# Reordering the first iteration of a pipelined attention stage: vector work, page sums and value-page loads

## The chip, the cores and the metric

The kernel runs on one core of one Trainium2 chip. The metric is the device time of one launch in microseconds (us); lower is better.

## The reference, cut to what matters

One layer of a hybrid decoder reads 1024 prompt rows and 8 sample rows (one new token each, 4096 tokens of paged cache behind it). One of its four head groups is stick-breaking attention: no softmax, each query takes from the keys behind it what the nearer keys have left.

```python
def block(inp):
    qi, pi = inp
    z = jnp.einsum('bqhd,bshd->bhqs', qi, kf) * Dh ** -0.5 + bias
    mask = kpos[None, :] < pi[:, None]
    l1mb = jnp.where(mask, jax.nn.log_sigmoid(-z), 0.0)
    after = lax.cumsum(l1mb, axis=3, reverse=True) - l1mb
    A = jnp.where(mask, jnp.exp(jax.nn.log_sigmoid(z) + after), 0.0)
    return jnp.einsum('bhqs,bshd->bqhd', A, vf)
...
k_past = cache_sb_k[l][page_table].reshape(DB, past, SB_HEADS, SB_DIM)
v_past = cache_sb_v[l][page_table].reshape(DB, past, SB_HEADS, SB_DIM)
```

The same function runs for the prompt (1024 queries, 1024 keys, 8 heads of 64) and for each of the 8 samples (one query, 32 pages of 128 keys). The projections of the prompt rows, `h @ w_in` (1032 rows, 1024 deep), feed it.

## The kernel before, in words

The function `stick_breaking_prompt` is one block of the program, about 400 us long, with a barrier before and after it. It does three things at once in GT = 4 iterations `i`, each of NU = 12 pieces `u` (the running number is `g = 12 i + u`):

- The prompt's attention for heads 2i and 2i+1. A piece is 128 queries by up to 512 keys. For each of the two heads TensorE (PE) makes scores, ScalarE (ACT) takes `keep = sigmoid(-z)` and `A = sigmoid(z)`, VectorE (DVE) scans `keep` from right to left into `left` (L946, or L950 where a second half continues) and multiplies it into `A` (L959). Two pieces later TensorE turns `A` (L1090) and ScalarE copies it out (`AT`, L871), and TensorE weighs the values (L1105). Pieces 0 to 3 are 128, 256, 384 and 512 wide.
- One third of a projection tile (24 matmuls, L387) for the next iteration, and, in pieces 2 to 4, the turning of V, the new tokens and K (L1119, L1143) into the two banks that `A` is turned into. `turn_tokens` therefore waits until ScalarE has copied out what stood in them (L871).
- The paged attention of one sample per iteration. SyncE (SP) loads 32 key pages as 16 pairs into a ring of 4 pairs (`ring`, L2147). GpSimd (POOL) multiplies each pair by the query (L2155). VectorE sums the heads (L2161, `reduce_keys`), adds the bias (L2170) and, after ScalarE's three functions (`softplus_tail`, L2177 to L2181), makes `cp_page_L` (L2185, `softplus`). TensorE sums that over the pages (L2193, `sum_pages`), VectorE makes the exponents (L2201 to L2208, `exponents`) and ScalarE the weights (L2213, `weights`). Then TensorE weighs 32 value pages (L2286), 16 pairs in a ring of 4 (`cp_values`, L2273).

Every engine runs its own list in program order. The order is written by hand: `REDUCES` says how many pairs of the next sample's keys VectorE sums in each piece, `GROUPS` when TensorE weighs value pages (two pairs each, the last in piece 11), `SUMMED` the piece of the page sums (piece 3 in the first iteration). SP's list is one long sequence of loads. A key load waits until VectorE has summed the pair four before it, a value load until TensorE has weighed the pair four before it, the load of a query (`load_query`) until GpSimd has used the last one 16 times, the load of a weight tile (`load_tile`, L355) until both halves of the tile before it are split off (L361 on ScalarE, L366 on VectorE). A wait holds up everything behind it on its engine.

The first sample's keys differ: the block before has summed 12 of its 16 pairs, and this block sums the last four in piece 0 (`reduce_keys(0, NP - FIRST_KEYS)`).

Of the kernel before, what the change touches and what calls it, by code (L numbers as in the profile page):

```python
# [20 lines left out]
GT = GW // P  # L21
# [671 lines left out]
def stick_breaking_prompt(nc, ctx, k, c_shared):  # L693
# [7 lines left out]
    kT, qT, vT, page_A, stream, keys = (c_shared.kT, c_shared.qT, c_shared.vT, c_shared.page_A, c_shared.stream,  # L701
                                        c_shared.keys)
# [13 lines left out]
    NU = len(pieces)  # L716
# [26 lines left out]
    NP = keys.PAIRS  # L743
    Z, TURN, Y = k.bank[3:5], (k.bank[5], k.bank[2]), k.bank[6]
    quad = lambda bank: bank[:, :].rearrange("p (b t) -> p b t", b=4)
    REDUCES = (2, 1, 2, 1, 2, 1, 2, 1, 2, 1, 1, 0)
    SUMMED = (3, 2, 2, 2)
    GROUPS = (5, 6, 7, 8, 9, 10, 11, 11), *((4, 5, 6, 7, 8, 9, 10, 11),) * (GT - 1)
    V_TURNED, NEW_TURNED, K_TURNED = 2, 3, 4
# [1 line left out]
    with nc.Block() as block:  # L751

        @block.sync
        def _(sp):
            def load_tile(j):
                c_shared.load_tile(sp, k, M + j)

            def load_keys(i, first, end):
                if i < GT:
                    for r in range(first, end):  # L760
                        keys.load_keys(sp, i, r)

            def load_query(i):
                if i < GT:
                    keys.load_query(sp, i)

            def load_values(i, first, end):
                for r in range(first, end if i < GT else first):
                    values.load_values(sp, i, r, keys.page_ids)

            load_tile(4)
            load_keys(0, FIRST_KEYS + 4, NP)
            values.setup_sync(sp)
            load_query(1)
            load_keys(1, 0, 4)
            load_values(0, 0, 4)
            for i in range(GT):
                load_keys(i + 1, 4, 6)
                load_tile(4 * i + 5)
                load_keys(i + 1, 6, 9)  # L780
                sp.wait_ge(tok_taken, 5 * i + 2)
                sp.sem_inc(sending, 1)
                sp.dma_start(k.sb_v_prompt[:, :, i * P:(i + 1) * P], v_tok[:]).then_inc(v_out, 16)
                load_keys(i + 1, 9, 10)
                load_tile(4 * i + 6)
                load_values(i, 4, 6)
                sp.wait_ge(tok_taken, 5 * i + 3)
                sp.sem_inc(sending, 1)
                sp.dma_start(k.sb_k_sample[:, i * P:(i + 1) * P], new_tok[:, 0]).then_inc(new_out, 16)
                sp.dma_start(k.sb_v_sample[:, i * P:(i + 1) * P], new_tok[:, 1]).then_inc(new_out, 16)  # L790
                load_keys(i + 1, 10, 12)
                load_values(i, 6, 8)
                sp.wait_ge(tok_taken, 5 * i + 5)
                sp.sem_inc(sending, 1)
                sp.dma_start(k.sb_k_prompt[:, :, i * P:(i + 1) * P], k_tok[:]).then_inc(k_out, 16)
                load_keys(i + 1, 12, 13)
                load_values(i, 8, 10)
                load_keys(i + 1, 13, 15)
                load_tile(4 * i + 7)
                load_values(i, 10, 12)  # L800
                load_keys(i + 1, 15, NP)
                load_values(i, 12, 14)
                load_query(i + 2)
                load_keys(i + 2, 0, 2)
                load_values(i, 14, NP)
                load_tile(4 * i + 8)
                load_keys(i + 2, 2, 4)
                load_values(i + 1, 0, 4)
                if i + 2 == GT:
                    sp.wait_ge(keys.z_ready.sem, keys.z_ready.at(GT - 1, NP))  # L810
                    flow.load(sp, 0, k.w_in[:, :, B_K:B_K + P])
                    flow.load(sp, 1, k.w_in[:, :, B_V:B_V + P])
            sp.wait_ge(v_out, 16 * GT)
            sp.wait_ge(k_out, 16 * GT)
            sp.wait_ge(new_out, 32 * GT)

        @block.scalar
        def _(act):
# [57 lines left out]
            for g in range(LAST + 3):  # L876
                i, u = g // NU, g % NU
                if g < LAST:
                    kept(2 * g)
                    kept(2 * g + 1)  # L880
                    stopped(2 * g)
                    stopped(2 * g + 1)
                if g in chunk_of:
                    take(*chunk_of[g])
                if 2 <= g < LAST + 2:
                    take_turned(2 * g - 4)
                    take_turned(2 * g - 3)
                if u == V_TURNED and i < GT:
                    if i:
                        act.wait_ge(v_out, 16 * i)  # L890
                    for q in range(2):
                        act.wait_ge(tok_turned, 5 * i + q + 1)
                        nc.scalar.activation(v_tok[:, 4 * q:4 * q + 4, :], quad(TURN[q]), ACT.Copy).then_inc(tok_taken, 1)
                if u == NEW_TURNED and i < GT:
                    act.wait_ge(tok_turned, 5 * i + 3)
                    if i:
                        act.wait_ge(new_out, 32 * i)
                    nc.scalar.activation(new_tok[:].rearrange("p a b -> p (a b)"), TURN[0][0:NB, 0:2 * P], ACT.Copy).then_inc(tok_taken, 1)
                if u == K_TURNED and i < GT:
                    if i:  # L900
                        act.wait_ge(k_out, 16 * i)
                    for q in range(2):
                        act.wait_ge(tok_turned, 5 * i + q + 4)
                        nc.scalar.activation(k_tok[:, 4 * q:4 * q + 4, :], quad(TURN[q]), ACT.Copy).then_inc(tok_taken, 1)
                if u % 3 == 0 and M + 4 * i + 4 + u // 3 < len(tiles):
                    stream.split_hi(act, M + 4 * i + 4 + u // 3)
                if i < GT and u == SUMMED[i] + 1:
                    load_tables(nc, act, LN_EXP)
                    act.wait_ge(values.weighed.sem, values.weighed.at(i, 0))
                    keys.weights(act, i)  # L910
                    load_tables(nc, act, SIGMOID)
                if g == 1 or u == NU - 1 and i + 1 < GT:
                    load_tables(nc, act, LN_EXP)
                    keys.softplus_tail(act, 0 if g == 1 else i + 1)
                    load_tables(nc, act, SIGMOID)
                if g == LAST:
                    load_tables(nc, act, LN_EXP)
                    gates.exponents(act)
                if i == GT - 1:
                    if u in (SPLIT, SPLIT + 1):  # L920
                        act.wait_ge(stream.projected, stream.made(len(tiles)))
                        flow.split_hi(act, u - SPLIT)
                    if u == SOFTEN:
                        load_tables(nc, act, LN_EXP)
                        gates.soften(act)
                        load_tables(nc, act, SIGMOID)

        @block.vector
        def _(dve):
# [48 lines left out]
            def reduce_keys(i, count):  # L978
                if i < GT:
                    for r in range(reduced[i], reduced[i] + count):  # L980
                        keys.reduce_keys(dve, i, r)
                    reduced[i] += count

            for g in range(LAST + 3):
                i, u = g // NU, g % NU
# [16 lines left out]
                    values.keep(dve, i - 1)  # L1002
                if i < GT and u == SUMMED[i]:
                    keys.exponents(dve, i)
                if g == 0:
                    reduce_keys(0, NP - FIRST_KEYS)
                    keys.add_bias(dve, 0)
                if i < GT:
                    reduce_keys(i + 1, REDUCES[u])
                if u == NU - 2 and i + 1 < GT:  # L1010
                    keys.add_bias(dve, i + 1)
                if g == 1 or u == NU - 1 and i + 1 < GT:
                    keys.softplus(dve, 0 if g == 1 else i + 1)
                if i == GT - 1:
                    if u == 3:
                        stream.wait_taken(dve, tile_of["IF", 0], 2)
# [1200 lines left out]
class PagedValues:  # L2217
# [48 lines left out]
    def load_values(self, queue, i, r, page_ids):  # L2266
        s = r % self.ring
        page = (i + self.first) * NPG - 2 * r + NPG - 1
        pages = [queue.value_load(page_ids[0:1, page - e:page - e + 1], min_val=0, max_val=self.k.n_phys - 1) for e in range(2)]
        queue.wait_ge(self.weighed.sem, self.weighed.at(i, r - self.ring + 1))  # L2270
        queue.sem_inc(self.sending, 1)
        for e in range(2):
            queue.dma_start(self.values[:, s, e, :], self.k.cache_v[bass.ds(pages[e] * PAGE, PAGE), :]).then_inc(self.V_in[s].sem, 16)  # L2273
# [478 lines left out]
```

## Time and profile before

| what | value |
|---|---|
| time, median of 3 runs | 1348.44 us (1342.71 to 1350.11) |
| time of the profiled execution | 1341.93 us |
| its span | 1340.2 us |
| TensorE matmul busy | 1221.2 us, 91% |
| VectorE busy | 822.8 us, 61% |
| ScalarE busy | 471.9 us, 35% |
| GpSimd busy | 386.9 us, 29% |

The span is first to last instruction of the profiled execution; 1.7 us of its time lie around it. Shares are over the whole span; the block of this change lies from about 98 to 495 us.

### The profile page before, as it was taken

The numbers are of one execution on the slowest core, as the hardware profiler recorded it, in microseconds if no ns is written. First come the engines' busy times: TensorE is split into PE (matmuls) and PEld (weight loads), VectorE is DVE, ScalarE is ACT, GpSimd is POOL, SyncE is SP. The second block draws the span as 40 slices with busy tenths as digits, with TensorE's granted clock in tenths as the row PEclk, the third lists the DMA queues.
The fourth block names the chain that finished last, engine by engine and source line by source line (L and its number), as shares of the span: only waits on it lengthen the run. The fifth ranks groups of instructions, "written<-read, shape, count | busy, mean of one in ns | idle before, by whom it ended". The sixth has DMA issues, their size and how long they took to land. (4 is left out here: it accounts for less than half of the span.)

```text
span 1340.2 us, 22564 instructions
## 1 busy us (share of the span) xinstructions
PE 1221.2 (91%) x7621; PEld 1025.0 (76%) x7621; DVE 822.8 (61%) x1096; ACT 471.9 (35%) x873; POOL 386.9 (29%) x261
## 2 busy tenths in 40 slices
PE   5887898989989869999999996999999998999997
PEld 5885676767768549899899896788888786568886
DVE  5757986978994553779798794443544344433211
ACT  6524544635545741132322324312222122321211
POOL 2475543444440015547564562000000000000000
PEclk9998998999999989999999997999999998999999
DMA  8775677477484456466556542856565663655220
GB/s 291 233 224 158 183 251 220 145 244 233 150 261 122 128 122 202 145 197 218 169 173 200 169 145 74 271 176 211 158 196 186 188 193 121 204 154 163 63 63 32
DMA packets 201029, 235.80 MB, mean 176 GB/s; under 512 B 13763, under 2 KB 122514, under 8 KB 200906
## 3 DMA queue, kind: packets, MB, share of 16 engines
q1 hardware_dynamic: 195282, 218.18, 53.0%
q0 software_dynamic: 5632, 16.18, 3.4%
q8 instruction: 61, 1.00, 0.3%
q14 instruction: 54, 0.44, 0.1%
HBM read 213.78 MB, written 20.63 MB: 175 GB/s over the span
## 5 line engine op out<-in xcount | busy, mean ns | idle before, releaser
L140 PE MATMUL bank<-xh,w_hi 128*128 128x344 f32 x864 | 290.2, 336 | 9.8 <-DVE bank L2259 9.8
L140 PE MATMUL bank<-xl,w_hi 128*128 128x344 f32 x864 | 279.8, 324 | 0.0
L140 PE MATMUL bank<-xh,w_lo 128*128 128x344 f32 x864 | 279.6, 324 | 0.0
L2155 POOL TENSOR_TENSOR ring<-ring,cp_q 128x1024 f32<-128x1024 f32 x64 | 164.6, 2591 | 144.4 <-DMA ring<-cache_sb_k 144.2
L2155 POOL TENSOR_TENSOR bp_keys<-bp_keys,bp_q 128x1024 f32<-128x1024 f32 x64 | 169.2, 2665 | 115.9 <-DMA bp_keys<-cache_sb_k 115.8
L140 PEld LDWEIGHTS bank<-xh,w_hi 128*128 128x128 f32 x864 | 166.4, 193 | 39.1 <-issue 15.0
L140 PEld LDWEIGHTS bank<-xl,w_hi 128*128 128x128 f32 x864 | 166.2, 192 | 1.2 <-issue 1.0
L140 PEld LDWEIGHTS bank<-xh,w_lo 128*128 128x128 f32 x864 | 165.8, 192 | 0.0
L387 PE MATMUL bank<-xh,w_hi 128*128 128x344 f32 x408 | 136.1, 334 | 2.5 <-DVE mix_cols L971 1.6
L387 PE MATMUL bank<-xh,w_lo 128*128 128x344 f32 x408 | 132.6, 325 | 0.0
L387 PE MATMUL bank<-xl,w_hi 128*128 128x344 f32 x408 | 132.3, 324 | 0.0
L2578 PE MATMUL bank<-o_w_hi,o_mix_hi 128*128 128x512 f32 x256 | 100.7, 393 | 2.2 <-ACT o_w_hi L2445 1.6
L2578 PE MATMUL bank<-o_w_hi,o_mix_lo 128*128 128x512 f32 x256 | 99.7, 389 | 0.0
L2578 PE MATMUL bank<-o_w_lo,o_mix_hi 128*128 128x512 f32 x256 | 99.6, 389 | 0.0
L946 DVE TENSOR_TENSOR_SCAN c_left<-c_keep,ones 128x128 f32<-128x128 f32 (+3 forms) x64 | 85.6, 1378 | 15.9 <-ACT c_keep L854 15.8
L127 DVE TENSOR_TENSOR w_lo<-ring,w_hi 128x1024 fp32r<-128x1024 f32 x36 | 57.2, 1589 | 58.2 <-ACT w_hi L123 58.2
L862 ACT ACTIVATE c_A<-bank,cp_page_bias 128x512 f32<-128x512 f32 (+3 forms) x96 | 51.3, 580 | 110.3 <-PE bank L1090 110.0
L2161 DVE TENSOR_REDUCE cp_page_z<-ring 128x16 f32<-128x1024 f32 x64 | 76.2, 1212 | 22.2 <-POOL ring L2155 22.2
L387 PEld LDWEIGHTS bank<-xh,w_hi 128*128 128x128 f32 x408 | 79.1, 194 | 12.6 <-issue 10.1
L2161 DVE TENSOR_REDUCE bp_page_z<-bp_keys 128x16 f32<-128x1024 f32 x64 | 74.9, 1213 | 20.9 <-POOL bp_keys L2155 20.8
L959 DVE TENSOR_TENSOR c_A<-c_A,c_left 128x512 f32<-128x512 f32 (+3 forms) x96 | 68.5, 749 | 24.3 <-ACT c_A L862 24.0
L387 PEld LDWEIGHTS bank<-xl,w_hi 128*128 128x128 f32 x408 | 78.9, 193 | 0.0
(368 smaller groups left out, 2024.5 us busy)
## 6 DMA issues: line engine op xcount, KB each, us to landing
ring<-cache_sb_k SPq DMA_DIRECT2D x128, 256.0 KB, 2.9
cp_values<-cache_sb_v SPq DMA_DIRECT2D x128, 256.0 KB, 3.1
bp_keys<-cache_sb_k SPq DMA_DIRECT2D x128, 256.0 KB, 3.2
dp_values<-cache_sb_v SPq DMA_DIRECT2D x128, 256.0 KB, 2.8
ring<-w_in SPq DMA_DIRECT2D x36, 512.0 KB, 5.8
o_raw<-w_out SPq DMA_DIRECT2D x8, 1024.0 KB, 5.4
c_w_raw<-w_in SPq DMA_DIRECT2D x15, 512.0 KB, 5.1
o_mix<-mix SPq DMA_DIRECT2D x7, 1024.0 KB, 6.2
```

Source lines behind the costliest of these rows:

```text
L127: self.nc.vector.tensor_tensor(self.lo[:, j % 2], self.raw[:, j % 2], self.hi[:, j % 2].bitcast(F32), ALU.subtract).then_inc(self.lo_ready, 1)
L140: last = self.nc.tensor.matmul(self.bank(j, c), w[:, j % 2, k, :], x[:, k, c * CH:(c + 1) * CH], start=(k == 0 and n == 0), stop=(k == KT ...
L387: last = self.nc.tensor.matmul(self.bank(j, c), w[:, k, :], x[:, k, columns], start=(k == 0 and m == 0), stop=(k == KT - 1 and m == 2))
L862: nc.scalar.activation(A[:, n % RA, 0:w], Z[h][:, 0:w], ACT.Sigmoid, bias=bias[:, 2 * i + h:2 * i + h + 1]).then_inc(sig_ready, 1)
L946: nc.vector.tensor_tensor_scan(left[:, n % RL, W - w:W][:, ::-1], keep[:, n % RK, W - w:W][:, ::-1], k.ones512[:, 0:w], 1.0, ALU.mult, ALU ...
L959: nc.vector.tensor_tensor(A[:, n % RA, 0:w], A[:, n % RA, 0:w], left[:, n % RL, W - w + 1:W + 1], ALU.mult).then_inc(A_ready, 1)
L2155: self.nc.gpsimd.tensor_tensor(self.keys[:, s], self.keys[:, s], q, ALU.mult).then_inc(self.scaled.sem, 1)
L2161: self.nc.vector.tensor_reduce(self.z[:, i % 2, :, 2 * r:2 * r + 2].rearrange("p h r -> p r h"), self.keys[:, r % self.ring].rearrange("p ...
L2578: last = nc.tensor.matmul(ACC[b % 3][h][:, :], m[:, b % 2, kk, :], w[:, kk, half(h)], start=first and n == 0, stop=final and n == 2)
```

## The change

No instruction is added or removed. Three lists of the first iteration are put in another order, and one place of SP's list in every iteration. On VectorE piece 1's scans and multiplications come before the first sample's last four key sums instead of behind them, the first sums of the next sample's keys move from piece 0 to piece 2, and the softplus of the first sample moves from piece 1 to piece 2, on ScalarE too. On SP four pairs of value pages go ahead of the next sample's query, a weight tile ahead of its keys, later value pages a few places down, and the last two pairs of value pages of an iteration ahead of the query load.

```diff
-    REDUCES = (2, 1, 2, 1, 2, 1, 2, 1, 2, 1, 1, 0)
+    REDUCES = (0, 0, 2, 2, 2, 2, 2, 2, 1, 2, 1, 0), *((2, 1, 2, 1, 2, 1, 2, 1, 2, 1, 1, 0),) * (GT - 1)
...
+            load_values(0, 0, 4)
             load_query(1)
+            load_tile(5)
             load_keys(1, 0, 4)
-            load_values(0, 0, 4)
             for i in range(GT):
                 load_keys(i + 1, 4, 6)
-                load_tile(4 * i + 5)
+                if i:
+                    load_tile(4 * i + 5)
...
                 load_tile(4 * i + 6)
-                load_values(i, 4, 6)
+                if i:
+                    load_values(i, 4, 6)
...
                 load_keys(i + 1, 10, 12)
-                load_values(i, 6, 8)
+                load_values(i, 6 if i else 4, 8 if i else 6)
...
                 load_keys(i + 1, 12, 13)
-                load_values(i, 8, 10)
+                load_values(i, 8 if i else 6, 10)
...
                 load_values(i, 12, 14)
+                load_values(i, 14, NP)
                 load_query(i + 2)
                 load_keys(i + 2, 0, 2)
-                load_values(i, 14, NP)
...
-                if g == 1 or u == NU - 1 and i + 1 < GT:
+                if g == 2 or u == NU - 1 and i + 1 < GT:
                     load_tables(nc, act, LN_EXP)
-                    keys.softplus_tail(act, 0 if g == 1 else i + 1)
+                    keys.softplus_tail(act, 0 if g == 2 else i + 1)
...
-                if g == 0:
+                if g == 1:
                     reduce_keys(0, NP - FIRST_KEYS)
                     keys.add_bias(dve, 0)
                 if i < GT:
-                    reduce_keys(i + 1, REDUCES[u])
+                    reduce_keys(i + 1, REDUCES[i][u])
...
-                if g == 1 or u == NU - 1 and i + 1 < GT:
-                    keys.softplus(dve, 0 if g == 1 else i + 1)
+                if g == 2 or u == NU - 1 and i + 1 < GT:
+                    keys.softplus(dve, 0 if g == 2 else i + 1)
```

VectorE's list before, from the weight split of piece 0 on (`c_left` is a scan, `c_A` its multiplication, `cp_page_z<-ring` a key sum):

```order
L366 TENSOR_TENSOR w_lo<-c_w_raw,w_hi 128x1024
L2161 TENSOR_REDUCE cp_page_z<-ring 128x2x8 x4
L2170 TENSOR_TENSOR cp_page_z<-cp_page_z,cp_page_bias 128x256
L2161 TENSOR_REDUCE cp_page_z<-ring 128x2x8 x2
L946 SCALAR_TENSOR_TENSOR c_left<-c_keep,ones 128x256 x2
L959 TENSOR_TENSOR c_A<-c_A,c_left 128x256 x2
L2161 TENSOR_REDUCE cp_page_z<-ring 128x2x8
L2185 SCALAR_TENSOR_TENSOR cp_page_L<-cp_page_z,cp_page_soft 128x256
L946 SCALAR_TENSOR_TENSOR c_left<-c_keep,ones 128x384 x2
L959 TENSOR_TENSOR c_A<-c_A,c_left 128x384 x2
L2161 TENSOR_REDUCE cp_page_z<-ring 128x2x8 x2
```

The same place of the changed kernel, whose line numbers are 3 higher:

```order
L366 TENSOR_TENSOR w_lo<-c_w_raw,w_hi 128x1024
L949 SCALAR_TENSOR_TENSOR c_left<-c_keep,ones 128x256 x2
L962 TENSOR_TENSOR c_A<-c_A,c_left 128x256 x2
L2164 TENSOR_REDUCE cp_page_z<-ring 128x2x8 x4
L2173 TENSOR_TENSOR cp_page_z<-cp_page_z,cp_page_bias 128x256
L949 SCALAR_TENSOR_TENSOR c_left<-c_keep,ones 128x384 x2
L962 TENSOR_TENSOR c_A<-c_A,c_left 128x384 x2
L2164 TENSOR_REDUCE cp_page_z<-ring 128x2x8 x2
L2188 SCALAR_TENSOR_TENSOR cp_page_L<-cp_page_z,cp_page_soft 128x256
```

The scans of pieces 1 and 2 now stand ahead of the sums that were ahead of them, and two sums of the next sample's keys stand between piece 2 and `cp_page_L`, where there were three before it.

SP's list at the block's start, before (`cp_q<-new_q` is the query of the second sample):

```order
L355 DMA c_w_raw<-w_in 128x8x128
L2253 DMA cp_own<-cp_y_rows 8x512 x4
L2137 DMA cp_q<-new_q 128x512
L2143 TENSOR_LOAD cp_page_ids
L2143 ISA x2
L2143 TENSOR_LOAD cp_page_ids
L2143 ISA x2
L2147 ISA
L2147 DMA ring<-cache_sb_k 128x512
```

And now, where the query and the tile come behind the fourth such pair of value pages:

```order
L2276 DMA cp_values<-cache_sb_v 128x512
L2276 ISA
L2276 DMA cp_values<-cache_sb_v 128x512
L2140 DMA cp_q<-new_q 128x512
L355 DMA c_w_raw<-w_in 128x8x128
L2146 TENSOR_LOAD cp_page_ids
L2146 ISA x2
L2146 TENSOR_LOAD cp_page_ids
L2146 ISA x2
L2150 ISA
L2150 DMA ring<-cache_sb_k 128x512
```

Eight value transfers, the query and a tile of weights now go before the first key page of the second sample.

## Rows read from the trace of the kernel before

**Rows 1.** The page, busy time by engine: us, share of the span, instructions.
```profile
PE 1221.2 (91%) x7621; PEld 1025.0 (76%) x7621; DVE 822.8 (61%) x1096; ACT 471.9 (35%) x873; POOL 386.9 (29%) x261
```

**Rows 2.** Busy time in three stretches: engines, PEclk (granted clock), DMA share, GB/s.
```profile
120.00:130.00 10.00, 5.46 (x20) 3.66 (x21) 10.00 (x12) 4.47 (x10) 4.40 (x2) 0.54 0.73 230
...
150.00:160.00 10.00, 7.58 (x50) 5.95 (x49) 9.96 (x14) 6.49 (x11) 2.65 (x1) 0.83 0.57 173
...
210.00:220.00 10.00, 10.00 (x67) 8.96 (x64) 1.33 (x4) 3.28 (x8) 4.71 (x2) 0.77 0.78 253
```

**Rows 3.** Timeline of PE: start, us, operation, [idle before, releaser].
```profile
124.54 1.94 PE L1119 MATMUL bank<-ident,c_vT 128*128 128x128 f32 x8 [9.92 <-ACT c_AT L871]
...
132.88 0.59 PE L2193 MATMUL bank<-cp_page_L,from_here 128*128 128x256 f32 x2
...
146.88 0.42 PE L387 MATMUL bank<-xh,w_hi 128*128 128x344 f32 x1 [1.63 <-DVE mix_cols L971]
...
155.99 0.72 PE L1072 MATMUL bank<-c_kT,c_qT 64*128 64x256 f32 x4 [2.42 <-ACT c_A L862]
...
208.31 1.89 PE L2286 MATMUL bank<-cp_values,c_page_A 128*8 128x512 f32 x8 [5.54 <-DMA cp_values<-cache_sb_v]
...
311.24 1.04 PE L2286 MATMUL bank<-cp_values,c_page_A 128*8 128x512 f32 x8 [1.17 <-DMA cp_values<-cache_sb_v]
```

**Rows 4.** Timeline of ACT in pieces 1, 2 and 4.
```profile
114.90 0.42 ACT L2177 ACTIVATE cp_page_soft<-cp_page_z 128x256 f32<-128x256 f32 x1 [3.75 <-DVE cp_page_z L2170]
...
122.36 0.58 ACT L854 ACTIVATE c_keep<-bank,c_minus_bias 128x384 f32<-128x384 f32 x1 [4.25 <-DVE c_left L946]
122.83 1.04 ACT L862 ACTIVATE c_A<-bank,cp_page_bias 128x384 f32<-128x384 f32 x2
...
126.52 0.60 ACT L893 ACTIVATE c_v_tok<-bank 128x512 f32<-128x512 f32 x1 [0.26 <-PE bank L1119]
...
151.52 0.68 ACT L2213 ACTIVATE c_page_A<-cp_page_z 128x256 f32<-128x256 f32 x1 [5.36 <-DVE cp_page_z L2208]
```

**Rows 5.** Timeline of DVE in pieces 0 to 3, then two later scans.
```profile
109.82 4.59 DVE L2161 TENSOR_REDUCE cp_page_z<-ring 128x16 f32<-128x1024 f32 x4
...
119.45 1.22 DVE L2161 TENSOR_REDUCE cp_page_z<-ring 128x16 f32<-128x1024 f32 x1 [1.01 <-POOL ring L2155]
120.59 4.37 DVE L946 TENSOR_TENSOR_SCAN c_left<-c_keep,ones 128x256 f32<-128x256 f32 x2
124.87 0.73 DVE L959 TENSOR_TENSOR c_A<-c_A,c_left 128x256 f32<-128x256 f32 x2
...
128.70 0.99 DVE L959 TENSOR_TENSOR c_A<-c_A,c_left 128x384 f32<-128x384 f32 x2
...
137.26 3.67 DVE L946 TENSOR_TENSOR_SCAN c_left<-c_keep,ones 128x512 f32<-128x512 f32 x2
...
163.59 1.26 DVE L946 TENSOR_TENSOR_SCAN c_left<-c_keep,ones 128x256 f32<-128x256 f32 x2
...
175.72 1.79 DVE L946 TENSOR_TENSOR_SCAN c_left<-c_keep,ones 128x384 f32<-128x384 f32 x2
```

**Rows 6.** Timeline of POOL: the key products of piece 0 to 2.
```profile
98.77 9.64 POOL L2155 TENSOR_TENSOR ring<-ring,cp_q 128x1024 f32<-128x1024 f32 x4
114.77 9.62 POOL L2155 TENSOR_TENSOR ring<-ring,cp_q 128x1024 f32<-128x1024 f32 x4 [6.36 <-DMA ring<-cache_sb_k]
```

**Rows 7.** Timeline of SP: transfers issued, x2 for a pair of pages.
```profile
111.28 7.62 SPq L2147 DMA_DIRECT2D ring<-cache_sb_k  x8
120.27 8.00 SPq L2273 DMA_DIRECT2D cp_values<-cache_sb_v  x8
...
152.80 0.86 SPq L2147 DMA_DIRECT2D ring<-cache_sb_k  x2
...
...
197.87 3.38 SPq L2147 DMA_DIRECT2D ring<-cache_sb_k  x4
202.62 3.14 SPq L2273 DMA_DIRECT2D cp_values<-cache_sb_v  x4
```

## The prediction, made before the changed kernel had run

> **What bounds the kernel now.** I read the busy times first, then TensorE's timeline for its gaps, then at each gap the timeline of the engine named as releaser, then SP's issues. TensorE is busy 91% of the span [rows 1] and its block ends at a barrier, so a gap that closes in this block is time off the end, as long as nothing opens behind it. The gaps that this change can reach are five. TensorE stands 9.92 us before it turns V in piece 2, 1.63 us in piece 5, 2.42 us ahead of piece 6, 5.54 us ahead of the last value pages of iteration 0, and 1.17 us at the same place of iteration 1 [rows 3]: 20.7 us in all. After such a gap the granted clock is down: a mean of 0.54 in 120 to 130 us, 0.83 in 150 to 160 us, 0.77 in 210 to 220 us [rows 2]. In the last of these TensorE is busy all the time, so 0.23 of 10 us, 2.3 us, is work done at 1.2 GHz that 2.4 GHz would have done sooner.
>
> Why the first gap is there: ScalarE could not write the second `keep` of piece 2 until VectorE had scanned the first head of piece 1 (4.25 us idle), and it copies `AT` out only behind that [rows 4]. VectorE came to that scan late: ahead of it stood four key sums (109.82, 4.59 us) and two sums of the second sample's keys, the last of which waited for GpSimd until 119.45. Then the two scans took 4.37 us where the same pair later takes 1.26 [rows 5]. GpSimd was multiplying from 114.77 to 124.39 [rows 6].
>
> **Part 1, the scans ahead of the sums.** VectorE now scans piece 1 at 109.8. GpSimd has finished its first four products at 108.4 [rows 6] and has no new keys, so I take the free durations: 1.26 and 0.73 us [rows 5]. The first scan is done at about 110.5, so ScalarE no longer waits for it. The softplus has left its piece 1 too, so ScalarE then waits only for TensorE to turn piece 0's `A`, because `A` is a ring of four. TensorE reaches that at 114.6, the start of its gap (124.54 less 9.92). From the start of `A` of piece 2 (122.83) to TensorE's turning of V (124.54) are 1.7 us [rows 3, 4]; 114.6 and 1.7 are 116.3. The gap shrinks from 9.92 to 1.7 us: **8.2 us gained** at this point.
>
> **Part 2, what is late next: the page sums.** Before, TensorE ran from 124.54 to L2193 at 132.88 without a wait [rows 3], 8.3 us; now it would be there at 124.6. It needs `cp_page_L`, which VectorE makes behind more work than before. VectorE: 109.8, piece 1 until 111.8, four sums 4.6 and the bias add (0.5, from 114.41 to ScalarE's start at 114.90) until 116.9 [rows 4, 5]. Then piece 2, free 1.79 and 0.99, until 119.7. Then two sums of the second sample's keys, which need GpSimd. The value pages are issued first, 8.0 us from about 103, then query and tile, so the first key pair goes out at about 113.5 instead of 111.3 [rows 7]; before, GpSimd started 3.5 us after that issue [rows 6, 7], now at about 117.3, a little later than 117.0 because 2 MB of values and a tile are in flight. At 2.4 us a pair, the second is done at 122.1, its sum at 123.3. ScalarE copies V out until 127.1 less 8.2, 118.9, and with a table load and three functions (2.6 us) has its part at 121.6. So `cp_page_L` is there at **123.7 at the earliest**: no wait. The other bound: each of the four two-input instructions of piece 2 waits for one of GpSimd's products, as piece 1's scans did (4.37 for 1.26, about 1.55 us more each; 2.4 at most) [rows 5, 6]. Then piece 2 ends at 126.4, the sums at 128.7, and one more wait puts `cp_page_L` at **130.0 at the latest**. I take half of the instructions as blocked, because GpSimd starts in the middle of piece 2: `cp_page_L` at 126.6. TensorE then waits 2.0 us, and the gain at this point is 132.88 less 126.6, **6.3 us** (2.9 to 8.2).
>
> **Part 3, the gaps of pieces 5 and 6.** VectorE starts piece 3 at 126.6 instead of 137.26 [rows 5]. With about 9 us of work there (scans, multiplications, gate, weight split, exponents; it took 14.2 us, until ScalarE's start at 151.52 [rows 4]) its gate product is done at 133 and its exponents at 136. TensorE, 6.3 us earlier, wants the bank of the gate product at 145.2 less 6.3, 138.9, so the 1.63 us go. ScalarE's wait for the exponents (5.36 us until 151.52 [rows 4]) goes too: it asks at 146.2 less 6.3, 139.9. That wait made the 2.42 us of piece 6, so these go as well, with about 1.3 us of low clock behind them (0.17 of 10 us [rows 2], less what fell in the gap). **5.3 us gained**, and TensorE stands 11.6 us earlier. If VectorE's piece 3 takes its 14.2 us again, it is still in time.
>
> **Part 4, SP's list.** From 152.80 to its last value pair at 205.8 SP issues without a stop [rows 7]: a pair costs it 2.2 us with reading the page numbers (four in 8.0 and a gap [rows 7]). Ahead of the last two value pairs stand the query and two key pairs (197.87); the value pairs go out at 202.62, and TensorE weighs them at 208.31 [rows 3, 7]. Putting them ahead of query and keys brings them 6.5 us forward, enough for the 5.54 us alone. But TensorE comes 11.6 us earlier too, and SP can't be shortened. The sum of key pair 7 in piece 5 unlocks key pair 11, and behind that stand 5 key and 12 value pairs, 17 times 2.25 and 1 us for a tile and a store, 39.3 us. VectorE ends piece 5 at about 152 (piece 6's scans started at 163.59 [rows 5], 11.6 less; the piece has one sum more than before, 1.2 us, which I take as covered because VectorE no longer comes late to it), so the last value pair is issued at 191.3 and usable 2.9 us later, as before, at 194.2. TensorE would be there at 202.8 less 11.6, 191.2, and waits 3.0 us. At this point the gain is 208.31 less 194.2, **14.1 us**, and a shorter gap leaves some 1 us of the 2.3 us of low clock. In iteration 1 the same swap closes the 1.17 us: its last value pairs go out behind a query and two key pairs there too. The price is that the next query and its first keys go out some 3 us later. I cost it at nothing: their first sums stand in piece 0 of the next iteration, behind its scans, and GpSimd has the time between. If that cover is gone, it costs VectorE, and two pieces later TensorE, up to those 3 us.
>
> **The sum.** 14.1, 1.0 and 1.2 are 16.3 us; against the profiled execution, 1341.9 less 16.3 is 1325.6. The median of the runs shown is 6.5 us above that execution, and 1348.4 less 16.3 is 1332.1. The two lie 0.5% apart, which is about what a measurement of this kernel can tell from no change. I predict 1331.
>
> **The rivals.** (a) *The port.* The key products of the second sample fall on VectorE's pieces 2 and 3 entirely. Piece 1's scans show the price, 3.1 us for two instructions [rows 5]. If all of piece 2 and the softplus wait, `cp_page_L` is there at 130.0, piece 3 ends 3.4 us later, and so do the sums that unlock SP's keys: the gain falls to 16.3 less 3.4, then 2 to 4 us more for pieces 3 to 5, some 10 us: 1332 of the profile, 1338 of the median. Against it: VectorE's sums, with one input, are not stretched (1.22 us beside GpSimd's products [rows 5]). The Trainium skill, page "SBUF — State Buffer", section "SBUF: two separate sides", says that VectorE with two inputs and GpSimd take a shared port in turn, for a whole instruction each. By that rule every one of the five waits out a product, and the time would be this rival's; the stretched scans agree with it.
> (b) *SP swallows it.* If the sums that unlock key pair 11 end at 160 or later, the 39.3 us of issue put the last value pair at 202 or later, and of everything only 5 us or less remain: within 0.5%, about 1344. For it: SP has no slack after 152.80. Against it: part 4 puts that sum at 152, and the whole spread of part 2 moves it by 3.4 us only.
> (c) *Slower.* The page sums become the new stall and a worse one. The first key pair waits behind 2.5 MB of values and weights. If it is usable only at 127 or later, `cp_page_L` comes at 133 or later, which is where the 8.2 us are gone; from 133 on TensorE's place is worse than before, all sums shift back by as much, and SP's last pair comes later than at 205.8. With keys at 132 the time is 1348 of the profile and 1355 of the median. Against it: 250 GB/s have been moved here [rows 2], which clears 2.5 MB in 10 us, from 103 to 113.
>
> **How the numbers follow.** The forecast (12 to 20 us off) has a chance of 0.60, (a) 0.20, (b) 0.13, (c) 0.07. Faster by over 0.5% is the forecast and (a), 0.80; the same is (b); slower is (c). The largest gain of the forecast, 20 us, gives 1322 of the profile and 1328 of the median, and 1320 is a little under the lower of them; to hold 8 in 10 the range must take in (a) and the edge of (b), 1343.
>
> **What would show it.** TensorE's idle before L1119 of V falls from 9.92 to about 2 us; before L2193 there is a new wait for VectorE of 0 to 5 us; the rows with 1.63 and 2.42 lose their idle; before the last L2286 of iteration 0 stand 2 to 4 us instead of 5.54. VectorE's scans of piece 1 take 1.3 us, those of piece 2 more than 1.79. SP issues without a stop from about 150 to 191. I am wrong if the wait before L2193 passes 5 us, if value pages are waited for in pieces 7 to 10, or if the block ends less than 12 us earlier.

## The result and the profile after

| | before | changed |
|---|---|---|
| median of 20 runs each, same chip in turn | 1348.36 us | 1341.53 us |
| ratio, 95% interval | | 0.9951 (0.9933 to 0.9969) |
| span of the profiled execution | 1340.2 us | 1340.5 us |
| from TensorE's first scores in the block to the next block's first product | 401.6 us | 394.2 us |

One of the changed kernel's 20 runs took 2010.37 us at a mean granted clock of 0.556, where the others took 1331 to 1349 us at 0.955 or more, and the ratio leaves it out.

The change gains 6.8 us, 0.5%, where 16.3 were forecast; 1341.5 lies inside the stated range of 1320 to 1343, but most of the forecast gain did not come. The two profiled executions have the same span, because this one gives 6 us back behind the block, in blocks that the change does not touch. That stretch, from the block's end to the program's, takes 840.3 us in the trace of before and 846.4 in this one, and between 835.1 and 847.0 in the twelve traces of this case, though none of the twelve kernels differs there: it varies from execution to execution. The medians are therefore the measure, and the traces are compared inside the block. Leads are counted from the block's first scores (98.32 us before, 99.88 now). At the block's end the changed kernel is 7.4 us ahead, which agrees with the medians.

TensorE's timeline of the changed kernel: the rows that answer to [rows 3] and still have an idle time, the last value pages of iteration 0, and what is new (start, us, operation, [idle before, releaser]; line numbers of the changed places are 3 higher):

```profile
119.00 1.06 PE L1122 MATMUL bank<-ident,c_vT 128*128 128x128 f32 x8 [1.64 <-ACT c_AT L874]
129.04 0.70 PE L2196 MATMUL bank<-cp_page_L,from_here 128*128 128x256 f32 x2 [3.72 <-DVE cp_page_L L2188]
...
159.56 0.42 PE L387 MATMUL bank<-xh,w_hi 128*128 128x344 f32 x1 [1.26 <-DVE mix_cols L974]
167.84 0.69 PE L1108 MATMUL bank<-c_AT,c_v_tok 128*64 128x128 f32 x4 [3.36 <-DVE mix_cols L969]
172.57 1.90 PE L2289 MATMUL bank<-cp_values,c_page_A 128*8 128x512 f32 x8 [4.04 <-DMA cp_values<-cache_sb_v]
...
205.42 1.90 PE L2289 MATMUL bank<-cp_values,c_page_A 128*8 128x512 f32 x16
...
272.74 0.44 PE L1108 MATMUL bank<-c_AT,c_v_tok 128*64 128x128 f32 x4 [3.94 <-DVE mix_cols L969]
```

The 9.92 us before the turning of V are 1.64, and the waits of 1.63, 2.42, 5.54 and 1.17 us are gone. In their place stand 3.72 us before the page sums, 1.26, 3.36 and 4.04 us around piece 7 of iteration 0, and 3.94 us in piece 7 of iteration 1. Of the stretch around the first piece 7, the busy times (PE, PEld, DVE, ACT, POOL), then the granted clock, the DMA share and GB/s:

```profile
150.00:160.00 10.00, 8.74 (x67) 6.22 (x64) 9.97 (x7) 4.62 (x11) 8.54 (x3) 1.00 0.62 187
160.00:170.00 10.00, 5.17 (x35) 4.51 (x34) 10.00 (x11) 3.39 (x6) 5.25 (x3) 0.87 0.55 167
170.00:180.00 10.00, 7.43 (x34) 4.68 (x35) 8.09 (x8) 1.05 (x2) 2.39 (x2) 0.62 0.87 279
```

VectorE is busy for 28 of these 30 us, while TensorE stands for 8.7 of them and its granted clock falls to 0.87 and 0.62. What VectorE did in pieces 4 to 7:

```profile
145.75 2.34 DVE L2164 TENSOR_REDUCE cp_page_z<-ring 128x16 f32<-128x1024 f32 x2
148.00 5.58 DVE L953 TENSOR_TENSOR_SCAN c_left<-c_keep,c_left,ones 128x513 f32<-128x513 f32 x2
153.50 5.58 DVE L962 TENSOR_TENSOR c_A<-c_A,c_left 128x512 f32<-128x512 f32 x2
...
159.62 2.34 DVE L2164 TENSOR_REDUCE cp_page_z<-ring 128x16 f32<-128x1024 f32 x2
...
167.10 0.68 DVE L969 TENSOR_TENSOR mix_cols<-bank,mix_cols 128x512 f32<-128x512 f32 x1
```

GpSimd's products and SP's issues beside it:

```profile
146.86 11.67 POOL L2158 TENSOR_TENSOR ring<-ring,cp_q 128x1024 f32<-128x1024 f32 x4 [9.19 <-DMA ring<-cache_sb_k]
```

```profile
143.48 5.36 SPq L2150 DMA_DIRECT2D ring<-cache_sb_k  x6
...
153.57 0.97 SPq L793 DMA_DIRECT2D out_v_sample<-c_new_tok  x1
161.11 3.61 SPq L2150 DMA_DIRECT2D ring<-cache_sb_k  x4
166.10 3.11 SPq L2276 DMA_DIRECT2D cp_values<-cache_sb_v  x4
...
195.48 7.57 SPq L2276 DMA_DIRECT2D cp_values<-cache_sb_v  x8
```

Four key sums end between 143 and 148 and free four ring slots nearly at once. The four products of those pairs fill 146.9 to 158.5 without a pause, and VectorE's two scans and two multiplications of piece 5 fill 148.0 to 159.1. The sums behind them end at 162. SP, which wants them for key pairs 10 and 11, stands from 154.5 to 161.1, and the value pages for piece 7 stand behind those key pairs. They go out at 166.1 to 169.2 and are used at 172.57.

The next table gives the lead of each kernel over the one before, in us of TensorE's place (worked out from the starts of the scores of a piece, each counted from its block's first scores; minus is ahead). "0/7" is piece 7 of iteration 0. The experiments e1 to e10 follow below:

| kernel | 0/3 | 0/4 | 0/7 | 0/8 | 0/11 | 1/1 | ratio to the runs of before, 95% interval |
|---|---|---|---|---|---|---|---|
| changed | -8.0 | -4.6 | -8.9 | +0.7 | +2.1 | -6.4 | 0.9951 (0.9933 to 0.9969) |
| e1 value pairs 4, 5 early | -8.5 | -5.3 | -8.2 | -4.5 | -4.5 | -9.2 | 0.9931 (0.9906 to 0.9956) |
| e2 short products | -8.0 | -4.2 | -7.1 | -4.7 | -3.9 | -10.2 | 0.9902 (0.9874 to 0.9930) |
| e3 last value pairs alone | 0.0 | -0.5 | -0.9 | -1.0 | -1.0 | -9.5 | 0.9957 (0.9930 to 0.9985) |
| e4 VectorE's part alone | -9.2 | -0.9 | -4.8 | +0.6 | +1.1 | +1.1 | 1.0047 (1.0017 to 1.0078) |
| e5 e1, sums spread | -8.9 | -4.1 | -8.0 | +0.3 | +5.8 | -0.6 | 0.9994 (0.9968 to 1.0020) |
| e6 e1, softplus first | -8.5 | -9.8 | -11.7 | -4.6 | -4.6 | -11.3 | 0.9913 (0.9879 to 0.9947) |
| e7 e5 and e6 | -9.1 | -10.4 | -10.9 | -0.5 | +2.4 | -2.0 | 0.9983 (0.9956 to 1.0009) |
| e8 changed, last value pairs back | -8.0 | -3.7 | -9.4 | +0.6 | +2.2 | +3.0 | 1.0024 (0.9997 to 1.0052) |
| e9 e6, one sum later, tile early | -8.0 | -9.3 | -12.1 | -4.4 | +1.0 | -4.6 | 0.9982 (0.9952 to 1.0013) |
| e10 e6, tile early | -8.6 | -9.9 | -12.2 | -4.2 | -2.6 | -11.2 | 0.9941 (0.9912 to 0.9969) |

The experiments of one group ran on one chip, 6 to 12 runs each, against the kernel before (medians of before 1345.6 for e1 to e4, 1347.0 for e5 to e8, 1348.2 for e9 and e10).

### The profile page after: what moved, and what is told of

The parts are those of the page before. It is cut to its first block and busy times, and to the rows that moved or that the text cites. A ratio compares the mean times of both kernels' runs of the same rounds, so it can differ in the third digit from the quotient of the medians.

```text
span 1340.5 us, 22564 instructions
## 1 busy us (share of the span) xinstructions
PE 1227.4 (92%) x7621; PEld 1030.9 (77%) x7621; DVE 835.7 (62%) x1096; ACT 472.6 (35%) x873; POOL 388.4 (29%) x261
## 5 line engine op out<-in xcount | busy, mean ns | idle before, releaser
L949 DVE TENSOR_TENSOR_SCAN c_left<-c_keep,ones 128x128 f32<-128x128 f32 (+3 forms) x64 | 89.2, 1434 | 10.8 <-ACT c_keep L857 10.8
L127 DVE TENSOR_TENSOR w_lo<-ring,w_hi 128x1024 fp32r<-128x1024 f32 x36 | 53.6, 1488 | 59.6 <-ACT w_hi L123 59.6
L962 DVE TENSOR_TENSOR c_A<-c_A,c_left 128x512 f32<-128x512 f32 (+3 forms) x96 | 77.1, 840 | 20.2 <-ACT c_A L865 20.0
```

The lines of the kernel that those rows point to most:

```text
L127: self.nc.vector.tensor_tensor(self.lo[:, j % 2], self.raw[:, j % 2], self.hi[:, j % 2].bitcast(F32), ALU.subtract).then_inc(self.lo_ready, 1)
L949: nc.vector.tensor_tensor_scan(left[:, n % RL, W - w:W][:, ::-1], keep[:, n % RK, W - w:W][:, ::-1], k.ones512[:, 0:w], 1.0, ALU.mult, ALU ...
L962: nc.vector.tensor_tensor(A[:, n % RA, 0:w], A[:, n % RA, 0:w], left[:, n % RL, W - w + 1:W + 1], ALU.mult).then_inc(A_ready, 1)
```

## The experiments

**e1: value pairs 4 and 5 at their old place.**

```diff
-                if i:
-                    load_values(i, 4, 6)
+                load_values(i, 4, 6)
...
-                load_values(i, 6 if i else 4, 8 if i else 6)
+                load_values(i, 6, 8)
...
-                load_values(i, 8 if i else 6, 10)
+                load_values(i, 8, 10)
```

> The changed kernel with value pairs 4 and 5 of iteration 0 back at their old place on SP, ahead of the new-token stores and key pairs 10 and 11 (pairs 6 to 9 go back with them); everything else stays changed. Theory A: piece 7 of iteration 0 lost 7.4 us in two waits that have different causes, and the 4.04 us for value pages come from their place behind two key pairs whose ring slots VectorE frees late, while SP stands idle from 154.5 to 161.1. Then the 4.04 us and most of the low clock behind them go, the 3.36 us for the gate product stay, and the time is 4 to 6 us under the changed kernel's 1341.5, about 1336. Rival (SP is full): what is issued earlier here is missing later, waits of 2 to 5 us open before the value pages of pieces 8 to 11, and the time stays at 1340 to 1342.

Measured: 1335.1 us. TensorE in pieces 7 and 11, and SP:

```profile
166.33 0.44 PE L1107 MATMUL bank<-c_AT,c_v_tok 128*64 128x128 f32 x4 [3.35 <-DVE mix_cols L968]
...
200.43 1.04 PE L2288 MATMUL bank<-cp_values,c_page_A 128*8 128x512 f32 x8 [2.14 <-DMA cp_values<-cache_sb_v]
```

```profile
151.52 3.55 SPq L2275 DMA_DIRECT2D cp_values<-cache_sb_v  x4
```

The value pages go out while SP would have stood still. The wait of 4.04 us is gone, the gate's 3.35 stay, as theory A had it. The wait for the last value pages reappears with 2.14 us: part of the rival's mechanism, on a much smaller scale than the gain. Between pieces 7 and 8 e1 loses 3.8 us, the changed kernel 9.6. The medians of e1 and of the changed kernel have intervals that overlap, so it is the trace that shows this.

**e2: short products.** The products of key pairs 6 to 10 of the second sample cover 64 columns of 512 in each page, so that sample's key scores are left partly unmultiplied.

```diff
-        self.nc.gpsimd.tensor_tensor(self.keys[:, s], self.keys[:, s], q, ALU.mult).then_inc(self.scaled.sem, 1)
+        few = SBD if i == 1 and 6 <= r < 11 else GW
+        self.nc.gpsimd.tensor_tensor(self.keys[:, s, :, 0:few], self.keys[:, s, :, 0:few], q[:, :, 0:few],
+                                     ALU.mult).then_inc(self.scaled.sem, 1)
```

> The changed kernel, with GpSimd's products of key pairs 6 to 10 of the second sample cut to 64 of 512 columns per page, so the key scores of that sample are not the reference's; order, waits and transfers stay. Theory A: VectorE's piece 5 (scans and multiplications 148.0 to 159.1, 11 us for what takes 3.8 alone) is held up by five products in a row, and with it the gate product and the sums that unlock SP's next key pairs. Then piece 5 takes 4 to 6 us, the 3.36 us for the gate product go, the sums of pairs 6 and 7 end 5 to 7 us earlier and the value pairs with them, so the 4.04 us go too: 7 to 9 us under the changed kernel, about 1333. Rival (order of SP alone): the value pages still wait 3 to 4 us, 3 us are gained at most, about 1338.5. Rival (VectorE is simply full): the scans stay long without the products and nothing moves.

Measured: 1330.1 us, a ratio of 0.9902, whose interval lies wholly below the changed kernel's. VectorE in piece 5:

```profile
150.51 2.47 DVE L953 TENSOR_TENSOR_SCAN c_left<-c_keep,c_left,ones 128x513 f32<-128x513 f32 x2 [0.79 <-ACT c_keep L857]
152.89 1.49 DVE L962 TENSOR_TENSOR c_A<-c_A,c_left 128x512 f32<-128x512 f32 x2
```

The same four instructions take 3.9 us instead of 11.1. The sums of pairs 6 and 7 are done 6 us earlier. The gate wait of piece 7 is gone; of the wait for value pages 1.92 us are left, with the key pairs still ahead of them. So it is GpSimd's products that hold VectorE up (four of them, not the five that I expected), and the rival that VectorE is simply full falls. The rival that SP's order does it alone is not answered by this run but by both together. Between pieces 7 and 8 the changed kernel loses 9.6 us, e1 3.8 and e2 2.4, and by piece 11 e1 is as far ahead as e2 (4.5 and 3.9 us). Either edit takes most of the loss: the value pages were late because they stood behind key pairs whose sums were late, and the two shares can't be added.

**e3: the last value pairs alone, on the kernel before.**

```diff
                 load_values(i, 12, 14)
+                load_values(i, 14, NP)
                 load_query(i + 2)
                 load_keys(i + 2, 0, 2)
-                load_values(i, 14, NP)
```

> The kernel before with one edit: the last two value pairs of an iteration go ahead of the next query and its first two key pairs. Theory A: the waits of 5.54 us in iteration 0 and 1.17 us in iteration 1 go, with some 2 us of low clock: 8 us under the kernel before, about 1340. Rival: the query and keys that come later hold up VectorE in the next iteration, 2 to 3 us come back, about 1343. If nothing moves, the wait was for bandwidth, not for the place in the list.

Measured: 1338.3 us, 7.3 under its before. TensorE and SP at the end of iteration 0, where [rows 3] have the 5.54 us:

```profile
202.00 1.90 PE L2286 MATMUL bank<-cp_values,c_page_A 128*8 128x512 f32 x16
```

```profile
191.44 8.35 SPq L2273 DMA_DIRECT2D cp_values<-cache_sb_v  x8
199.91 0.36 SPq L2137 DMA_DIRECT2D cp_q<-new_q  x1
```

All 16 products go without a wait. This one edit is worth as much as the whole change: the two ratios differ by far less than their intervals. In the trace it is worth more: at the block's end e3 is 12.2 us ahead, the changed kernel 7.4, e1 10.1 and e6 10.0 (one trace each).

**e4: VectorE's and ScalarE's part alone, on the kernel before.** Its edit is the part of the change's diff from `REDUCES`, `softplus_tail`, `reduce_keys` and `softplus`; SP's list is that of before.

> The kernel before with VectorE's and ScalarE's edits alone (scans of piece 1 ahead of the last key sums, softplus in piece 2, the new table of sums); SP's list as before. Theory A: TensorE is 8 to 10 us earlier at piece 7, the gate wait of 3 us appears in piece 7, the value pages of piece 7 come in time, and the wait for the last value pages grows from 5.54 to 8 us or more because SP's list has no slack: 2 to 5 us under the kernel before, 1343 to 1346. Rival (the VectorE part is worth its whole 8 us): 1340. Rival (the burst takes everything back): 1348.

Measured: 1351.1 us, slower by 0.47%, beyond the worst of the rivals. TensorE:

```profile
117.39 1.06 PE L1119 MATMUL bank<-ident,c_vT 128*128 128x128 f32 x8 [1.64 <-ACT c_AT L871]
131.69 1.22 PE L2193 MATMUL bank<-cp_page_L,from_here 128*128 128x256 f32 x2 [7.99 <-DVE cp_page_L L2185]
...
171.44 0.69 PE L1105 MATMUL bank<-c_AT,c_v_tok 128*64 128x128 f32 x4 [4.60 <-DVE mix_cols L966]
...
211.34 1.89 PE L2286 MATMUL bank<-cp_values,c_page_A 128*8 128x512 f32 x8 [6.37 <-DMA cp_values<-cache_sb_v]
```

The 8.3 us gained before V are paid back within 15 us of time. Without the value pages ahead of them the first key pairs come earlier, GpSimd starts at 117.71, and piece 2 runs into the products. VectorE:

```profile
117.76 6.13 DVE L946 TENSOR_TENSOR_SCAN c_left<-c_keep,ones 128x384 f32<-128x384 f32 x2
123.81 5.24 DVE L959 TENSOR_TENSOR c_A<-c_A,c_left 128x384 f32<-128x384 f32 x2
```

That is rival (a) of the prediction, and more than its price: the two scans take 6.13 us for 1.79, the two multiplications 5.24 for 0.99, and TensorE waits 7.99 us for `cp_page_L` where the rival had 5.4. The changed kernel escapes it by the value pages ahead of the keys: its piece 2 scans take 1.80 us.

**e5: the sums spread.** On e1:

```diff
-    REDUCES = (0, 0, 2, 2, 2, 2, 2, 2, 1, 2, 1, 0), ...
+    REDUCES = (0, 0, 2, 1, 2, 1, 2, 2, 2, 2, 2, 0), ...
```

> e1 with the first iteration's table of key sums spread to (0, 0, 2, 1, 2, 1, 2, 2, 2, 2, 2, 0), so that fewer ring slots come free at once ahead of piece 5. Theory A (GpSimd's burst of four or five products in piece 5 holds VectorE): three products at most fall on piece 5, its scans and multiplications take 6 to 8 us instead of 11, and the gate wait of 3.35 us in piece 7 falls under 1.5: 2 to 3 us under e1's 1335, about 1332.5. Rival (SP's list has no slack): the sums that unlock key pairs 10 and 11 come a piece later, value pages of pieces 8 to 11 are waited for by 2 to 4 us, and the time is 1335 or more.

Measured: 1344.7 us, all of e1's gain lost. The time is the rival's, and so is its reason, but the main wait is another one. In piece 5, VectorE's scans and multiplications still take 9.9 us beside three products, not 6 to 8. The load of key pair 9 needs the sum of pair 5, now in piece 5, and the tile of V and the value pages stand behind that load on SP, which stands still from 150.2 to 160.4. VectorE then waits for the tile's other half, and TensorE for VectorE. Value pages are waited for too, by 3.06 us in piece 10.

```profile
167.83 1.23 DVE L366 TENSOR_TENSOR w_lo<-c_w_raw,w_hi 128x1024 fp32r<-128x1024 f32 x1 [5.80 <-ACT w_hi L361]
```

```profile
171.96 0.69 PE L1107 MATMUL bank<-c_AT,c_v_tok 128*64 128x128 f32 x4 [7.53 <-DVE mix_cols L968]
```

**e6: softplus ahead of the two sums.** On e1:

```diff
+                if g == 2:
+                    keys.softplus(dve, 0)
                 if i < GT:
                     reduce_keys(i + 1, REDUCES[i][u])
...
-                if g == 2 or u == NU - 1 and i + 1 < GT:
-                    keys.softplus(dve, 0 if g == 2 else i + 1)
+                if u == NU - 1 and i + 1 < GT:
+                    keys.softplus(dve, i + 1)
```

> e1 with VectorE's softplus of piece 2 ahead of the two sums of the second sample's keys instead of behind them. Theory A: cp_page_L waits for ScalarE only (its part ends 3.4 us after its table load, before the first of the two sums could start), so the 3.37 us before the page sums fall under 0.5, and TensorE is 3 us earlier at piece 4. The following pieces have the gate wait of piece 7 and SP's list behind them, which may take 1 to 3 us back: 1332 to 1335. Rival (all swallowed): the gate wait in piece 7 grows from 3.35 to over 5.5, and the time stays 1335.

Measured: 1334.9 us against 1347.0, ratio 0.9913, the lowest of all that compute everything. The wait before the page sums is gone and TensorE is 4.5 us further at piece 4 than in e1. Waits for VectorE in pieces 5 to 7 then sum to 8 us and take back all but 0.1 of it by piece 8 (-4.6 against e1's -4.5), not the one gate wait that the rival named:

```profile
139.32 0.66 PE L387 MATMUL bank<-xh,w_hi 128*128 128x344 f32 x1 [2.27 <-DVE mix_cols L973]
159.46 0.65 PE L387 MATMUL bank<-xh,w_hi 128*128 128x344 f32 x1 [3.96 <-DVE mix_cols L973]
167.74 0.44 PE L1109 MATMUL bank<-c_AT,c_v_tok 128*64 128x128 f32 x4 [1.83 <-DVE mix_cols L968]
```

At 1/1 it leads e1 by 2.1 us, at the block's end by nothing (10.0 and 10.1 us ahead of before). Whether it beats e1 is not settled by the medians (0.9931 and 0.9913 overlap); that it beats the kernel before is.

**e7: both.** e5's table and e6's order of VectorE together. 

> e5 and e6 together. Theory A: both waits fall, 5 us under e1's 1335, 1330. Rival (SP's list has no slack): the wait before the last value pages of iteration 0, 2.1 us in e1, grows to over 4 us and the time stays at 1333 to 1335.

Measured: 1342.8 us, 8 us and more above both forecasts. The wait that grew is the gate wait of piece 7 (7.84 us, from the tile, as in e5); the one before the last value pages is 2.36 us.

**e8: the changed kernel with the last value pairs back behind query and keys** (e3's edit undone on it).

> The changed kernel with one edit undone: the last two value pairs stand behind the next query and its first two key pairs again. If the parts add up, this gives back what e3 gained alone (7 us of the median, 12 in its trace): 1345 to 1349, and the first iteration's reordering was worth 0 to 2 us by itself. Rival (the reordering was worth more and hid e3's share): 1341 to 1343.

Measured: 1349.6 us, 1.0024 (0.9997 to 1.0052). The figures fit parts that add up: 0.9957 times 1.0024 is 0.9981, against 0.9951 measured for both, within the intervals; and at 1/1 e3's lead of 9.5 us less e8's lag of 3.0 is the changed kernel's 6.4. At the end of iteration 0 it has the old wait, grown:

```profile
212.12 1.89 PE L2289 MATMUL bank<-cp_values,c_page_A 128*8 128x512 f32 x8 [6.72 <-DMA cp_values<-cache_sb_v]
```

The whole reordering of the first iteration, without that one move, gains nothing that can be measured.

**e9 and e10: the tile out of the way.** e10 puts the tile of V ahead of key pair 8 in e6; e9 also takes one sum out of piece 4 (table 0, 0, 2, 2, 1, 2, 2, 2, 2, 2, 1, 0).

```diff
-                load_keys(i + 1, 6, 9)
+                load_keys(i + 1, 6, 8)
+                if not i:
+                    load_tile(6)
+                load_keys(i + 1, 8, 9)
...
                 load_keys(i + 1, 9, 10)
-                load_tile(4 * i + 6)
+                if i:
+                    load_tile(4 * i + 6)
```

> e6 with one key sum less in piece 4 (table 0, 0, 2, 2, 1, 2, 2, 2, 2, 2, 1, 0) and the weight tile of V ahead of key pair 8 on SP, so that the tile is not held up by that sum as it was in e5. Theory A (burst in piece 5): one product less falls on piece 5, the 3.96 us of piece 6 fall to 1.5, 2 us under e6's 1335. Rival (SP has no slack, and the sums are what feeds it): the wait before the last value pages grows from 1.7 to 4 us or more and the time is e6's or above.

> e6 with the weight tile of V ahead of key pair 8 on SP and nothing else. e5 said that the tile's place matters only where the key sum ahead of it is late; here that sum is done in piece 4 and the tile is waited for by under 1 us, so the time is e6's, 1335, within 0.3%. If it is more than 4 us faster, the tile was part of the gate waits of pieces 6 and 7.

Measured: e9 1342.9 us, e10 1339.4 us. In e9 the tile is early and its 7.5 us do not return, but value pages are waited for in pieces 7, 8, 9, 10 and 11, by 1.1 to 2.1 us each; SP stands from 150.1 to 159.1 for the sum of pair 5 and can't make it up. So both later sums that were tried (e5, e9) cost SP, tile or not. In e10 the waits of pieces 5 to 7 sum to 8.8 us, 8.1 in e6, so the tile's place was not what made them. e10's lead at 1/1 is e6's (-11.2 to -11.3); its median ratio overlaps with e6's.

## Why the prediction was wrong

- **Which gaps TensorE has and what makes them: right.** The four whose waits are named above closed, the fifth shrank to 1.64 us; new ones came.
- **Part 1: right.** 8.2 us forecast at the turning of V, 8.0 measured (0/3); idle 1.7 forecast, 1.64 measured.
- **Part 2: the place right, the cause mostly not.** The wait before the page sums is 3.72 us, forecast 2.0 with bounds of 0 and 5.4. (Four waits of 1.55 us after 119.7 end at 125.9, not at the 126.4 of the text, so the upper bound is 0.5 us high.) I had put it down to the port. In fact piece 2's scans took their free 1.80 us, and VectorE then waited 3.29 and 1.04 us for products: keys issued at 115.9 were multiplied from 121.7, 5.8 us later instead of the 3.8 that I took (113.5 to 117.3), behind 2 MB of value pages. The port made 1.0 us of it (`cp_page_L` itself took 1.41 us, 0.41 before). e6 shows that the wait comes from VectorE's order: with `cp_page_L` ahead of the two sums it is gone.
- **Part 3: right at pieces 5 and 6, 9.6 us undone in piece 7.** The lead at 0/7 is 8.9 us, forecast 11.6; part 2 was short by 1.7 of that. Piece 3's scans and multiplications alone took 9.9 us, more than the 9 that I gave to the whole piece; the spare time hid it.
- **Part 4 is the step that failed, in the sentence "VectorE ends piece 5 at about 152 (... 1.2 us, which I take as covered ...)".** It ended at 162. I had the rival (a), the port, priced on piece 2 and spread thinly over 3 to 5, but never asked when the ring slots come free. Two sums each in pieces 3 and 4, close behind each other, release four key pairs together, and their products fall on piece 5, whose scans are the widest. e2 shows it: without the products 3.9 us instead of 11.1 (5.7 in the kernel before). The second mistake is in the same part: I followed only the last value pair through SP's list. The change also moves value pairs 4 and 5 behind key pairs 10 and 11, which wait for the very sums that are late, and TensorE needs them first, in piece 7. e1 shows it: 4.04 us gone with their old place. The term of the sum that was mis-sized is the 14.1 us at the last value pages. Counted from the block's first scores they are weighed at 105.5 us, 110.0 before: 4.4 us gained there, and 6.4 by piece 1 of iteration 1. The 39.3 us of issue behind the sum of key pair 7 were about right (from 162.0 to 203.0, when the last value pair was out); their start was 10 us late. That is what rival (b) asked for (a sum at 160 or later, the last value pair at 202 or later), brought about by rival (a)'s port, and the gain lies between theirs. The trace of before already had such a burst, in piece 3: two multiplications that take 1.3 us elsewhere took 5.5 there. I had not read this row:

```profile
140.85 5.54 DVE L959 TENSOR_TENSOR c_A<-c_A,c_left 128x512 f32<-128x512 f32 x2
```

- **The swap of the last value pairs: right, and mis-sized as a share.** I gave it 2.5 us in iteration 0 (5.54 less the 3.0 that stay) because SP would be late anyway. Alone it is worth 7.3 us of the median (e3), in the changed kernel all of the gain (e8), for piece 7 had used up the lead that it was to compete with. Its price, which I put at nothing, is the 3.94 us in piece 7 of iteration 1 (3.91 in e3, under 1 before): two of GpSimd's products now fall on VectorE's two multiplications of piece 6, which take 5.07 us there and 0.74 before. Against it stand 1.50 and 2.51 us of waiting for value pages in pieces 8 and 9 of that iteration, which are gone in both and which I had not listed.
- **The Trainium skill**, page "SBUF — State Buffer", section "SBUF: two separate sides": by its rule a VectorE instruction with two inputs waits out a whole GpSimd instruction that reads SBUF, as the products do. e2, and in e4 the 5.24 us for two multiplications that take 0.99 together, beside products of 2.4 us each, agree with it; the one-input sums stayed at 1.22 us or less in all twelve traces. I should have given that rule piece 5 as well as piece 2.
- What would have shown me wrong was written down: value pages waited for in pieces 7 to 10 (4.04 us in piece 7), and a block that ends less than 12 us earlier (7.4). Both came.

What stays open: whether the first iteration's reordering, once mended as in e1 or e6, is worth anything on top of e3's one line. The intervals of e1, e3 and e6 overlap, and no run took e6 without its swap.

## What to carry to other kernels

In a ring fed through one issuing queue, look up what each consumer step frees, not only what it waits for: sums brought close together free slots together, and the work that follows comes as a burst, here on GpSimd, whose products hold up VectorE. When loads are moved in an in-order queue, follow the first consumer of each one, not the last. And test the parts alone: here one moved line carried the gain (e3), and all the others together were worth nothing that can be measured (e8).

## What the runs showed of the hardware

GpSimd's products of 2.35 us and VectorE's scans or multiplications that read two operands take turns: four such VectorE instructions took 11.1 us beside four products, 3.9 us without (changed kernel and e2). GpSimd's own products were stretched too, from 2.35 to about 3.3 us where such VectorE instructions ran beside them, and not beside the one-input sums (2.35 to 2.40 us from 121.7 to 128.7). One of piece 3:

```profile
134.37 3.30 POOL L2158 TENSOR_TENSOR ring<-ring,cp_q 128x1024 f32<-128x1024 f32 x1
```

SP needs 1.9 us for a pair of pages whose numbers it reads first: in 195.48 to 203.05 us it issued the eight pages of four pairs without a wait. At this pace there was no room for a late sum. Whether the issuing or the transfers set it is not shown: the DMA share was 0.73 to 0.88 in the four stretches of 10 us from 170 to 210 us, and no run changes one without the other.
